# Weight buffers, f and two places of h at chosen byte offsets within 512, in a two-block transformer kernel

### What does this kernel compute?

```python
def swiglu_ffn(x, g, w_gate, w_up, w_down):        # d_ff = 2816, four times
    h = rms_norm(x, g)
    return (jax.nn.silu(h @ w_gate) * (h @ w_up)) @ w_down
...
x = x + 0.5 * swiglu_ffn(x, ...)
h = rms_norm(x, mix_norm)
p = h @ w_in                                       # attention, mLSTM and gates from its columns
...
x = x + merged @ w_out
```

### What does the change do?

The tensors get explicit addresses. Slot i of `w_hi` and `w_lo` begins at remainder `W_REST[i]` by 512. The f of feed-forward part n begins at `F_REST[n]`. Parts 1 and 3 get an h of their own (at 448 and 64), that of all other parts stays where it was. The order and the number of instructions, their shapes and waits stay.

```diff
+SBUF_START, SBUF_END = 16512, 229368
+W_REST = (128, 160, 192, 256, 448, 512)
+F_REST = (448, 128, 0, 32)
+H_REST = (None, 448, None, 64)
...
+    def __call__(self, name, shape, dt=F32, rest=None):
+        if rest is not None:
+            self.at += (rest - self.at) % 512
+        size = 4
+        for n in shape[1:]:
+            size *= n
+        t = self.nc.alloc_sbuf_tensor_at(name, shape, dt, offset=self.at, align_bytes=32)
+        self.at += (size + 31) // 32 * 32
...
-        self.w_hi = [sb(ctx, f"w_hi{i}", [P, UNIT], F32R) for i in range(STAGES)]
-        self.w_lo = [sb(ctx, f"w_lo{i}", [P, UNIT], F32R) for i in range(STAGES)]
+        self.w_hi = [sb(f"w_hi{i}", [P, UNIT], F32R, W_REST[i]) for i in range(STAGES)]
+        self.w_lo = [sb(f"w_lo{i}", [P, UNIT], F32R, W_REST[i]) for i in range(STAGES)]
...
+        self.h_of = [(self.h_hi, self.h_lo)] * 8
...
+            self.f_hi.append(sb(f"f_hi{n}", [P, FC, S], F32R, F_REST[n]))
+            self.f_lo.append(sb(f"f_lo{n}", [P, FC, S], F32R, F_REST[n]))
+            self.act_buf.append([sb(f"act_buf{n}_{i}", [P, 1024]) for i in range(2)])
+            if n in (1, 3):
+                self.h_of[(0, 2, 3, 7)[n]] = tuple(sb(f"h{n}_{part}", [P, DC, S], F32R, H_REST[n]) for part in ("hi", "lo"))
...
-                whole(gate, DC, n0, nw, form, m.h_hi, m.h_lo, pairs[0])
-                whole(up, DC, n0, nw, form, m.h_hi, m.h_lo, pairs[1])
+                whole(gate, DC, n0, nw, form, *m.h_of[(0, 2, 3, 7)[n]], pairs[0])
+                whole(up, DC, n0, nw, form, *m.h_of[(0, 2, 3, 7)[n]], pairs[1])
...
-        hi = m.mem_hi if i == 4 else m.h_hi
+        hi = m.mem_hi if i == 4 else m.h_of[i][0]
...
-        hi, lo = (m.mem_hi, m.mem_lo) if i == 4 else (m.h_hi, m.h_lo)
+        hi, lo = (m.mem_hi, m.mem_lo) if i == 4 else m.h_of[i]
```

More of the change, by code:

```diff
@@ L98, with __init__, branch @@
 Sems = namedtuple("Sems", SEMS.split())
+class Space:
+    def __init__(self, nc, at):
+        self.nc, self.at = nc, at
+    def __call__(self, name, shape, dt=F32, rest=None):
[6 more added lines that the diff above has]
+        self.at += (size + 31) // 32 * 32
+        assert self.at <= SBUF_END, (name, self.at)
+        return t
+    def branch(self):
+        return Space(self.nc, self.at)
@@ L114, in __init__ @@
-        self.w_lo = [sb(ctx, f"w_lo{i}", [P, UNIT], F32R) for i in range(STAGES)]
[L115 to L121, removed]
+        sb = Space(nc, SBUF_START)
+        self.x = sb("x", [P, T, D])
@@ new lines, in __init__ @@
+        self.xr = sb("xr", [P, T, D])
+        self.h_hi = sb("h_hi", [P, DC, S], F32R)
+        self.h_lo = sb("h_lo", [P, DC, S], F32R)
+        self.stage = [sb(f"stage{i}", [P, UNIT]) for i in range(STAGES)]
+        self.w_hi = [sb(f"w_hi{i}", [P, UNIT], F32R, W_REST[i]) for i in range(STAGES)]
+        self.w_lo = [sb(f"w_lo{i}", [P, UNIT], F32R, W_REST[i]) for i in range(STAGES)]
+        self.par = sb("par", [P, N_PARAMS])
+        self.ident = sb("ident", [P, P])
+        self.causal = sb("causal", [P, 2 * P])
@@ L122, in __init__ @@
+        self.stat = sb("stat", [P, T, 4])
+        self.post_stat = sb("post_stat", [P, T, 4])
+        self.pre_gain = sb("pre_gain", [P, D])
+        self.half_pow = sb("half_pow", [P, 32])
         self.pair = [ctx.enter_context(nc.psum_tensor(f"pair{i}", [P, 1024], F32)) for i in range(4)]
         self.f_hi, self.f_lo, self.act_buf = [], [], []
[L125 to L179, removed]
@@ new lines, in __init__, with ffn_tiles @@
+        self.h_of = [(self.h_hi, self.h_lo)] * 8
+        def ffn_tiles(n, sb):
+            self.f_hi.append(sb(f"f_hi{n}", [P, FC, S], F32R, F_REST[n]))
[3 more added lines that the diff above has]
+                self.h_of[(0, 2, 3, 7)[n]] = tuple(sb(f"h{n}_{part}", [P, DC, S], F32R, H_REST[n]) for part in ("hi", "lo"))
+        ffn_tiles(0, sb.branch())
@@ new lines, in __init__ @@
+        mix = sb.branch()
+        self.ya_hi, self.ya_lo = mix("ya_hi", [P, 4, S], F32R), mix("ya_lo", [P, 4, S], F32R)
+        self.yb_hi, self.yb_lo = mix("yb_hi", [P, 4, S], F32R), mix("yb_lo", [P, 4, S], F32R)
+        self.xpad = mix("xpad", [P, 4, S + 3])
+        self.mv, self.mo = mix("mv", [P, T, 512]), mix("mo", [P, T, 512])
+        self.kvn = mix("kvn", [P, T, 336])
+        self.ga, self.gb = mix("ga", [P, DC, S]), mix("gb", [P, DC, S])
+        self.w_mq, self.w_mk = mix("w_mq", [P, 4, 64]), mix("w_mk", [P, 4, 64])
@@ new lines, in __init__ @@
+        self.head_g = mix("head_g", [P, 512])
+        self.chunked = mix("chunked", [P, 2 * P])
+        self.q_raw = mix("q_raw", [P, T, 512])
+        self.q_nrm = mix("q_nrm", [P, T, 640])
+        self.rr = mix("rr", [P, 22])
+        self.ikk = mix("ikk", [P, T, 2, 64])
+        self.qT, self.kT = mix("qT", [P, 4, S]), mix("kT", [P, S])
+        self.ikT, self.iqT = mix("ikT", [P, S]), mix("iqT", [P, 4, S])
+        self.work = [mix(f"work{t}", [P, P * (t + 1)]) for t in range(T)]
+        self.top = mix("top", [P, 8])
@@ new lines, in __init__ @@
+        self.big = mix("big", [P, 2 * 1024])
+        self.mq, self.mk = mix("mq", [P, 2, S]), mix("mk", [P, 2, S])
+        self.dm = [mix(f"dm{t}", [P, 4, P * (t + 1)]) for t in range(T)]
+        self.mt, self.nmt, self.ft, self.den = (mix(n, [P, T, 4]) for n in ("mt", "nmt", "ft", "den"))
+        self.wt = [mix(f"wt{i}", [P, 384]) for i in range(2)]
+        self.rh = mix("rh", [P, T * 4])
+        self.nmax_a, self.tot_a = mix("nmax_a", [P, T, 8]), mix("tot_a", [P, T, 8])
+        ffn_tiles(1, sb.branch())
@@ new lines, in __init__ @@
+        second = sb.branch()
+        self.y = second("y", [P, T, D])
+        self.xk, self.xv = second("xk", [P, DC, S]), second("xv", [P, T, D])
+        self.gpost = second("gpost", [P, D])
+        memory = second.branch()
+        self.mem_hi, self.mem_lo = memory("mem_hi", [P, DC, S], F32R), memory("mem_lo", [P, DC, S], F32R)
+        ffn_tiles(2, memory.branch())
+        mix = memory.branch()
+        self.alibi = mix("alibi", [P, 2, 2, 2, S])
+        self.qT2, self.kT2 = mix("qT2", [P, 4, S]), mix("kT2", [P, 4, S])
@@ new lines, in __init__ @@
+        self.v2 = mix("v2", [P, T, 512])
+        self.sc2 = [mix(f"sc2_{t}", [P, 8, P * (t + 1)]) for t in range(T)]
+        self.pt2 = [mix(f"pt2_{i}", [P, 384])[:] for i in range(4)]
+        self.win0 = mix("win0", [P, 4, WIN])
+        self.pw = mix("pw", [P, 4, P])
+        self.nmax_m, self.tot_m = mix("nmax_m", [P, T, 8]), mix("tot_m", [P, T, 8])
+        mix = memory.branch()
+        self.xq = mix("xq", [P, DC, S])
+        self.pr = mix("pr", [P, T, 4, S])
+        self.nmax_x, self.tot_x = mix("nmax_x", [P, T, 4]), mix("tot_x", [P, T, 4])
@@ L181, in __init__ @@
+        self.ptx = [mix(f"ptx{i}", [P, 512]) for i in range(4)]
+        ffn_tiles(3, second.branch())
         xr = self.xr
```

### Where does the old version spend its time?

The page is one execution under the profiler, slowest core; times in us unless marked ns, Lnnn a source line. Parts: engine busy times, 40 slices in busy tenths (PEclk is TensorE's granted clock), DMA queues, the critical chain, the costliest instruction groups (busy, mean ns, idle before and its releaser), DMA issues.

```text
span 1197.2 us, 17705 instructions
## 1 busy us (share of the span) xinstructions
PE 1151.9 (96%) x7518; PEld 1042.9 (87%) x7518; DVE 699.4 (58%) x768; ACT 554.9 (46%) x719; POOL 134.3 (11%) x99
## 2 busy tenths in 40 slices
PE   6999999989899999999999999999999998999998
PEld 5999988877789889998889999888987986999986
DVE  5665644579726765565475575454747537665643
ACT  5544443553743444444354454444746435544441
POOL 1000001434310100000030000014232003000000
PEclk9999999999899999999999999999999999999999
DMA  8756655544443475656576566538344533756550
GB/s 296 222 174 194 181 180 159 163 160 126 133 126 127 141 243 178 178 175 195 175 224 216 159 212 193 187 130 303 129 158 156 197 106 128 222 179 194 177 175 36
DMA packets 112335, 209.71 MB, mean 175 GB/s; under 512 B 8688, under 2 KB 18048, under 8 KB 112128
## 3 DMA queue, kind: packets, MB, share of 16 engines
q1 hardware_dynamic: 109568, 198.60, 52.6%
q0 software_dynamic: 2688, 9.98, 2.6%
HBM read 207.50 MB, written 1.05 MB: 174 GB/s over the span
## 4 chain that ended last, share of the span: by engine, by line
PE 82%; DVE 9%; ACT 3%; POOL 2%; issue 2%; DMA 1%; DVEq 0%; POOLq 0%; ACTq 0%
PE pair L395 81%; DVE w_lo L1273 3%; PE pair L399 2%; DVE xr L1299 1%; ACT w_hi L916 1%; DVE work L1520 1%; DVE work L1537 1%; POOL stat L1819 1%; DMA pre_gain<-in_ffn_norm 1%; ACT xr L922 0%; DVE top L1535 0%; DVE xr L1469 0%; DVE xr L1549 0%; POOL xr L1909 0%; POOL xr L1907 0%
## 5 line engine op out<-in xcount | busy, mean ns | idle before, releaser
L1273 DVE TENSOR_TENSOR w_lo<-stage,w_hi 128x1024 fp32r<-128x1024 f32 x351 | 436.7, 1257 | 280.2 <-ACT w_hi L916 278.1
L916 ACT CAST w_hi<-stage 128x1024 fp32r<-128x1024 f32 (+1 forms) x375 | 387.7, 1047 | 341.1 <-PE pair L395 332.8
L395 PE MATMUL pair<-h_hi,w_hi 128*128 128x256 f32 x1504 | 429.9, 286 | 2.8 <-POOL w_lo L1801 1.4
L395 PE MATMUL pair<-h_lo,w_hi 128*128 128x256 f32 x1504 | 426.9, 284 | 0.0
L395 PE MATMUL pair<-h_hi,w_lo 128*128 128x256 f32 x1504 | 426.8, 284 | 0.0
L395 PEld LDWEIGHTS pair<-h_hi,w_hi 128*128 128x128 f32 x1504 | 290.0, 193 | 7.7 <-issue 5.0
L395 PEld LDWEIGHTS pair<-h_lo,w_hi 128*128 128x128 f32 x1504 | 290.0, 193 | 0.3
L395 PEld LDWEIGHTS pair<-h_hi,w_lo 128*128 128x128 f32 x1504 | 289.9, 193 | 0.0
L395 PE MATMUL pair<-w_hi,f_hi 128*128 128x512 f32 x352 | 139.5, 396 | 0.0
L395 PE MATMUL pair<-w_hi,f_lo 128*128 128x512 f32 x352 | 139.2, 396 | 0.0
L395 PE MATMUL pair<-w_lo,f_hi 128*128 128x512 f32 x352 | 139.2, 395 | 0.0
(11 more groups left out here) (254 smaller groups left out, 918.6 us busy)
## 6 DMA issues: line engine op xcount, KB each, us to landing
stage<-in_ffn_w_gate SPq DMA_DIRECT2D x88, 512.0 KB, 4.6
stage<-in_ffn_w_up SPq DMA_DIRECT2D x88, 512.0 KB, 4.3
stage<-in_ffn_w_down SPq DMA_DIRECT2D x88, 512.0 KB, 4.0
stage<-in_w_in SPq DMA_DIRECT2D x52, 512.0 KB, 4.4
stage<-in_w_out SPq DMA_DIRECT2D x16, 512.0 KB, 4.0
stage<-in_xa_wkv SPq DMA_DIRECT2D x16, 512.0 KB, 4.4
stage<-in_xa_wq SPq DMA_DIRECT2D x8, 512.0 KB, 4.2
stage<-in_xa_wo SPq DMA_DIRECT2D x8, 512.0 KB, 3.7
```

The lines of the kernel that those rows point to most:

```text
L395: return e.matmul(o, l, r, start=start, stop=stop, skip_group_check=True)
L916: e.copy(m.w_hi[u % STAGES][:, 0:w], m.stage[u % STAGES][:, 0:w]).then_inc(s.hi, 1)
L1273: e.tensor_tensor(m.w_lo[slot][:, 0:w], m.stage[slot][:, 0:w], m.w_hi[slot][:, 0:w].bitcast(F32), ALU.subtract).then_inc(s.lo, 1)
```

### How long did it take before?

| what | value |
|---|---|
| time, median of 3 runs (lowest to highest) | 1200.49 us (1198.18 to 1200.86) |
| profiled execution: its own time, and its span | 1199.03 us, 1197.2 us |
| TensorE busy in matmuls | 1151.9 us (96% of the span) |
| TensorE loading weights (overlaps) | 1042.9 us (87%) |
| VectorE, ScalarE, GpSimd busy | 699.4, 554.9, 134.3 us |
| chain that ended last, by engine | PE 82%, DVE 9%, ACT 3%, POOL 2% |
| its largest line | `pair` at L395, 81% |
| matmuls with 256 columns of h moving | 3 x 1504 |
| matmuls with 512 columns of w moving and f stationary | 3 x 352 |
| the same with h stationary | 3 x 288 |
| starts of two neighbours of the latter, at 400.06 and 400.29 us | 0.23 us apart (0.68 us for three) |
| mean granted TensorE clock | 0.991 |

### What was expected?

The prediction took TensorE to bound the kernel, its matmuls covering 1151.9 of 1197.2 us. From 1200.5 us it took 14.5 us for matmuls moving h and nothing for those with f stationary, giving 1186 us, between 1168 and 1203.

### Faster or slower?

The edit saved 0.82% of the run time.

| | before | after |
|---|---|---|
| time, median (lowest to highest), 4 runs each | 1200.67 us (1198.18 to 1202.39) | 1189.99 us (1189.25 to 1190.73) |
| ratio, with its 95% interval | | 0.9918 (0.9896 to 0.9939) |
| span of the profiled execution | 1197.2 us | 1187.4 us |
| TensorE busy | 1151.9 us | 1141.6 us |

What follows compares the result with a forecast made beforehand.

Steps and rivals of the forecast that it cites:

- TensorE's pace bounds the kernel: Whole kernel: TensorE matmuls cover 1151.9 of 1197.2 us and 81% of the last chain, so its gain reaches the end.
- an equal remainder is what costs: 256-column matmuls: h and w at one remainder by 512 take 0.120 us each; a differing remainder saves 0.002 to 0.007.
- something else moves the spacing too: Matmuls with mem moving, 320 bytes from w: 0.113 us each in one stretch, 0.118 in another, so remainder isn't everything.
- The middle gain of 3.5 ns on 4136 matmuls, 14.5 us: Matmuls moving h: about 11/12 of 4512 meet w at another remainder, gaining 0.0035 us each; bounds 8 and 28 us.
- Nothing counted for the other form: 1056 matmuls with f stationary and w moving, 0.233 us each before: new f offsets count nothing, plus or minus 7 us.
- the prediction's case for a slower kernel: Spacing doesn't follow the moving remainder; 864 h-stationary matmuls go from 0.227 to 0.233, costing 5 us: 1206 us; slower 0.13.

### Why was the prediction right, and which terms were off?

The prediction was 1186 us, between 1168 and 1203; the kernel took 1189.99 us. The main cause of the gain of 10.7 us is this: a 256-column matmul starts 120.0 ns after the one before it when the stationary weights and the moving h begin at the same byte offset within 512, and 113.3 to 119.7 ns after it at the other pairs. The change lowered the mean over all 4512 matmuls that move h from 119.9 to 117.8 ns, which is 9.6 us. With the weight buffers moved alone the kernel took 1188.99 us; with f and two places of h moved alone, 1193.74 us. With all weights at 448 and h at 128, the best pair seen, it took 1169.5 us, and the spacing was 113.3 ns in most of that kernel.

- That TensorE's pace bounds the kernel and that what it gains reaches the end: right. TensorE's busy time fell by 10.3 us and the span by 9.8 us, with the other engines' busy times within 1.1 us of what they were.
- That an equal remainder is what costs: right. Two matmuls whose tensors lie at an equal remainder of 448 show 120.0 ns too, so the place itself doesn't matter, the pair does. The remark that something else moves the spacing too was right as well: with all weights at 128 and h at 64, one and the same pair ran at 118 ns and then at 113.
- The middle gain of 3.5 ns on 4136 matmuls, 14.5 us: mis-sized. It was 9.6 us. The smaller part, about 0.8 us, is the number of matmuls. The prediction let 376 of the 4512 keep an equal remainder, and they are about 608: 464 where slot 0 (128) meets the h that stays, and 144 where slot 4 meets the new h of part 1, both at 448, which the prediction overlooked. The other 4.1 us are the size: 9.6 us over the remaining 3904 is 2.5 ns. Of the new pairs only w at 448 with h at 128 reached 113.6 ns; most were at 117 to 118.5.
- Nothing counted for the other form, with 7 us of doubt: the doubt held it. Matmuls with f stationary gained 1.5 ns each in the mean, 1056 x 1.5 = 1.6 us. Those with h stationary lost about 4 ns each, 864 x 4 = 3.5 us, as the prediction's case for a slower kernel feared (5 us there). That case was wrong in the rest, that moving h off the weights' remainder brings nothing.
- These sum to 9.6 + 1.6 - 3.5 = 7.7 us. The trace before also held a stretch of 4 us at a granted clock of 0.59, which cost it 1.5 us in the profiled execution. That makes 9.2 of the 9.8 us between the two profiled spans. Between the medians lie 10.7 us, with an interval of about 7 to 13, so the sum agrees with them too. Both misses made the forecast too fast, by 4.9 us in the gain and by 1.9 us in the other form, 6.8 us together. That it came within 4 us of the time is in part luck, since the clock's 1.5 us had no term.

The Trainium skill ("TensorE: Matmul & The Clock Gate", section "Part 2: What happens when you issue a matmul") says that TensorE has two independent read ports, and that loading the next weights takes no SBUF bandwidth from the running matmul. As a rule on time these traces don't bear it out: at a granted clock of 1.00, with VectorE, ScalarE and GpSimd idle and a DMA share of 0.00 and 0.05, the same order of loads and matmuls takes 120 ns per matmul with equal start offsets and 113 ns with the weights moved. Whether the two reads are what collides, and which would wait, was tried by moving w_lo alone; all three spacings of a triple (hi by hi, lo by hi, hi by lo) came out alike, at 117 to 119 ns, so that stays open.

### What carries over to other kernels?

Where TensorE is busy throughout, read the spacing of starts, not the duration, and look for tensors of the same form that differ only in where they lie: such a difference in the trace can be a gain that needs no new instruction. Choose the offset of the stationary tensor against that of the moving one, pair by pair and for each form by itself: here equal was the worst seen for 256 columns of h moving and the best seen for 512 columns of w moving. Gains from the two sides need not add up: the weights alone gained 11.5 us, f and two places of h alone 6.7 us, and both together 10.7 us, while one constant pair (all weights at 448, h at 128) gained 31. Read a pair's spacing in more than one stretch, since the same pair can show two.

### What did the runs show of the hardware?

Matmuls at the lower clock level (1.2 GHz) pay nothing for the offsets. Where the granted clock of the kernel before fell to that level (0.50 from 250 to 252 us), the starts lie 256 columns at 1.2 GHz apart (213 ns), with h and w at an equal remainder (first two lines) as with `yb` at another one (last two, in the stretch where the granted clock was 0.59). The timeline of TensorE before:

```profile
250.02 0.41 PE L395 MATMUL pair<-h_lo,w_hi 128*128 128x256 f32 x1
...
251.30 0.41 PE L395 MATMUL pair<-h_lo,w_hi 128*128 128x256 f32 x1
...
383.11 0.41 PE L395 MATMUL pair<-yb_hi,w_lo 128*128 128x256 f32 x1
...
384.39 0.41 PE L395 MATMUL pair<-yb_hi,w_lo 128*128 128x256 f32 x1
```

Six starts take 1.28 us in both, 0.213 each. Half of that, 107 ns, is an estimate for 256 columns at 2.4 GHz; 120.0 is 13 ns above it and 113.3 is 7 ns above it.

The spacing has two steady values at one pair of offsets. With all weights at 448 the matmuls of part 2 run at 113 ns until eight transposes break the stream at 676.49 us, and at 118 ns from then on to the part's end. Timeline of that kernel on both sides of it:

```profile
672.07 0.28 PE L421 MATMUL pair<-h_hi,w_hi 128*128 128x256 f32 x1
...
674.11 0.28 PE L421 MATMUL pair<-h_hi,w_hi 128*128 128x256 f32 x1
...
676.49 1.04 PE L425 MATMUL pair<-ident,xr 128*128 128x128 f32 x8
...
700.51 0.28 PE L421 MATMUL pair<-h_hi,w_hi 128*128 128x256 f32 x1
...
702.63 0.28 PE L421 MATMUL pair<-h_hi,w_hi 128*128 128x256 f32 x1
```

Eighteen starts take 2.04 us (0.113) ahead of it and 2.12 us (0.118) behind it, and no tensor has moved. It goes the other way too: with all weights at 128 and h at 64, the first 72 matmuls of part 3 ran at 0.118 and those behind eight transposes at 0.113. The kernel before held the same thing: its two stretches that moved `mem` lay at one pair of remainders and ran at 0.113 and 0.118. Where both w_hi and w_lo have h's remainder, these traces show 119.7 to 120.0 ns at full clock and no second value. So at other pairs something beside the offsets counts. The value changed where the stream was broken, but other breaks left it as it was, so what picks it stays open.
